# Input in four pieces, retention with values stationary, and feature turns inside the attention loops of a three-layer kernel

**Profile.** How to read it: one execution, slowest core, us unless ns; L and a number is a source line. 1 busy time by engine, 2 the same in 40 slices (tenths; PEclk the granted TensorE clock), 3 DMA queues, 4 the chain that set the end, 5 groups by cost and what they waited for, 6 DMA issues and landing times.

```text
span 1464.4 us, 19696 instructions
## 1 busy us (share of the span) xinstructions
PE 1404.9 (96%) x7313; PEld 1102.1 (75%) x7313; DVE 593.2 (41%) x1130; ACT 611.8 (42%) x1155; POOL 626.4 (43%) x345
## 2 busy tenths in 40 slices
PE   6999999999999999999999998898999999999999
PEld 5787887678778786666786687785788888888887
DVE  1104103732362244777343777978322332332000
ACT  4212222734123237888353665356343443443110
POOL 2763543564346523332335662520134444434441
PEclk9999999999999998999999999999999999999999
DMA  7553532012225420112123231102022323233230
GB/s 197 118 99 90 115 102 77 2 38 86 81 79 171 116 72 1 34 41 81 58 72 132 73 108 57 59 8 108 30 87 86 100 86 100 90 96 93 94 115 29
DMA packets 78399, 120.25 MB, mean 82 GB/s; under 512 B 8448, under 2 KB 41392, under 8 KB 77936
## 3 DMA queue, kind: packets, MB, share of 16 engines
q1 hardware_dynamic: 76096, 114.21, 26.9%
q0 software_dynamic: 2208, 4.98, 1.2%
q10 hardware_dynamic: 16, 0.00, 0.0%
HBM read 114.95 MB, written 4.19 MB: 81 GB/s over the span
## 4 chain that ended last, share of the span: by engine, by line
PE 77%; issue 8%; POOL 5%; DVE 3%; ACT 3%; DMA 2%; DVEq 1%; POOLq 1%; SPq 0%; ACTq 0%
PE psum L1685 20%; PE psum L1687 20%; PE psum L1686 20%; POOL weight_low L495 4%; PE psum L1734 3%; PE psum L1717 3%; PE psum L1697 3%; PE psum L1664 1%; PE psum L1845 1%; PE psum L2048 1%; PE psum L2024 1%; PE psum L1832 1%; ACT pair_probs L785 1%; POOL rstd L519 1%; DVEq L1412 1%
## 5 line engine op out<-in xcount | busy, mean ns | idle before, releaser
L495 POOL TENSOR_TENSOR weight_low<-weight_raw,weight_high 128x1024 fp32r<-128x1024 f32 x188 | 459.3, 2447 | 612.9 <-ACT weight_high L715 312.8
L1685 PE MATMUL psum<-act_ring,weight_high 128*128 128x512 f32 x704 | 282.8, 402 | 0.4 <-issue 0.4
L1687 PE MATMUL psum<-act_ring,weight_low 128*128 128x512 f32 x704 | 277.5, 394 | 0.0
L1686 PE MATMUL psum<-act_ring,weight_high 128*128 128x512 f32 x704 | 277.2, 394 | 0.0
L715 ACT ACTIVATE weight_high<-weight_raw 128x1024 fp32r<-128x1024 f32 x104 | 109.9, 1060 | 387.8 <-PE psum L1687 378.8
L1685 PE MATMUL psum<-weight_high,act_ring 128*128 128x512 f32 x480 | 193.4, 403 | 2.9 <-DVE odd_k L1292 2.3
L1687 PE MATMUL psum<-weight_high,act_ring 128*128 128x512 f32 x480 | 190.2, 396 | 0.0
L1686 PE MATMUL psum<-weight_low,act_ring 128*128 128x512 f32 x480 | 190.1, 396 | 0.0
L1685 PEld LDWEIGHTS psum<-act_ring,weight_high 128*128 128x128 f32 x704 | 132.6, 188 | 35.8 <-issue 5.2
L1687 PEld LDWEIGHTS psum<-act_ring,weight_low 128*128 128x128 f32 x704 | 132.4, 188 | 33.9
L1686 PEld LDWEIGHTS psum<-act_ring,weight_high 128*128 128x128 f32 x704 | 132.6, 188 | 30.7
(11 more groups left out here) (357 smaller groups left out, 2115.7 us busy)
## 6 DMA issues: line engine op xcount, KB each, us to landing
weight_raw<-in_w_ffn_in SPq DMA_DIRECT2D x88, 256.0 KB
weight_raw<-in_even_w_in SPq DMA_DIRECT2D x32, 512.0 KB
weight_raw<-in_w_in SPq DMA_DIRECT2D x24, 512.0 KB
weight_raw<-in_w_ffn_out SPq DMA_DIRECT2D x22, 512.0 KB
weight_raw<-in_odd_w_in SPq DMA_DIRECT2D x20, 512.0 KB
weight_raw<-in_even_w_out SPq DMA_DIRECT2D x8, 512.0 KB
weight_raw<-in_odd_w_in SPq DMA_DIRECT2D x16, 256.0 KB
weight_raw<-in_odd_w_out SPq DMA_DIRECT2D x8, 512.0 KB
```

Of the source, the lines that this page charges most:

```text
L495: nc.gpsimd.tensor_tensor(WL[:, r], RAW[:, r], WH[:, r].bitcast(f32), ALU.subtract).then_inc(split_ready, 1)
L1685: mm(bank, hi_l, hi_r, start=start, stop=False, skip_group_check=True)
L1686: mm(bank, hi_l, lo_r, start=False, stop=False, skip_group_check=True)
L1687: return mm(bank, lo_l, hi_r, start=False, stop=stop, skip_group_check=True)
```

**Timings so far.**

| what | before |
|---|---|
| time, median of 3 | 1466.04 us (1464.92 to 1466.94) |
| time of the profiled execution | 1466.22 us |
| its span in the profile | 1464.4 us |
| TensorE busy | 1404.9 us (96%) |
| TensorE weight loads | 1102.1 us (75%) |
| VectorE, ScalarE, GpSimd busy | 593.2, 611.8, 626.4 us |
| mean granted TensorE clock | 0.988 of full speed |

**Computes.**

```python
def even_layer(x, norm_g, w_in, b_f, gn_g, w_out):
    h = rms_norm(x, norm_g)
    u = h @ w_in
    # split into fox q, k, v, forget gate, retention q, k, v, and z
    # fox: softmax(q k^T / 8 + c_q - c_k, causal) @ v, per head of 64
    # retention: (q k^T * decay, causal) @ v, per head of 64, then a group norm
    return x + (mixed * silu(z)) @ w_out
```

**Change tried.** x is loaded in four pieces of 256 columns, each followed by a weight chunk of the first block. ScalarE preloads its table; TensorE runs eight dummy products before the first gain turn and eight more after the first two feature turns. VectorE writes the low part of the first weight chunk. The high parts of chunks 0 to 3 and the features stand in another order with the squares, and on GpSimd the row rstd stands ahead of the small split.

In retention the values become the stationary operand and the weighted scores the moving one, so the result lies with features on partitions. ScalarE copies it to SBUF, TensorE turns it back, and ScalarE takes it from PSUM as before. The turn of the last pair stands behind the scores of the first step of the forgetting attention.

In each of the three attentions the first three feature turns stand in the last two steps of the loop and the other five between the products of the output projection's first block; banks, the order of features and the order of weight rows follow from that. Eight dummy products ahead of the last layer's feature turns are gone. The same edits in the odd layer are left out below.

```diff
@@ -47,6 +47,20 @@
 FFN_ORDER = (0, 2, 1, 3)
 STEP_TILES = (1, 0, 3, 2)
 LATE_FIRST = (2, 3, 0, 1)
+FEATURE_BANKS = (6, 4, 5, 7)
+FEATURE_ORDER = {"even_y": (0, 1, 4, 5, 6, 7, 2, 3), "sec_y": (0, 1, 2, 3, 6, 7, 4, 5)}
+OUT_ROWS = {"even_out": (0, 2, 3, 1), "odd_out": (0, 1, 2, 3), "sec_out": (0, 1, 3, 2)}
+
+
+def feature_at(use, at):
+
+    return FEATURE_ORDER.get(use, range(NK))[at], FEATURE_BANKS[at % 4]
+
+
+def place_of(use, k):
+
+    return list(FEATURE_ORDER.get(use, range(NK))).index(k)
+
...
@@ -408,11 +422,9 @@
             we = w["even_w_in"][0]
             x = w["x"][0].rearrange("(t p) d -> p t d", p=P)
             sp.dma_start(ID[:, :], c["identity"]).then_inc(sem("identity"), 16)
-            chunk(0, [(0, we[0:256, 0:512])])
-            sp.dma_start(X[:, :, 0:512], x[:, :, 0:512]).then_inc(sem("x_loaded0"), 16)
-            chunk(1, [(0, we[256:512, 0:512])])
-            sp.dma_start(X[:, :, 512:D], x[:, :, 512:D]).then_inc(sem("x_loaded1"), 16)
-            for r in range(2, R):
+            for r in range(R):
+                sp.dma_start(X[:, :, 256 * r:256 * r + 256], x[:, :, 256 * r:256 * r + 256]).then_inc(
+                    sem(f"x_loaded{r}"), 16)
                 chunk(r, [(0, we[256 * r:256 * r + 256, 0:512])])
             sp.dma_start(H[:, 0:2, :], w["mem_2"][0].rearrange("(t p) d -> p t d", p=P)).then_inc(sem("mem_loaded"), 16)
             small(0, we, 1536)
...
@@ -530,9 +543,10 @@
             nc.gpsimd.memset(GAIN[:, G_HG, 4:8], 1.0).then_inc(sem("half_ready"), 1)
             pool.wait_ge(sem("half_ready"), 1)
 
-            split(0, 1)
+            pool.wait_ge(split_ready, 1)
+            split(0, 1, range(1, R))
+            rstd("even")
             small_split(0)
-            rstd("even")
             rstd("mem")
             split(CH["even_qk"] + R, 1)
...
@@ -750,13 +764,14 @@
 
             def features(use, gain, ks=range(NK)):
 
-                for k in ks:
-                    act.wait_ge(turned, AT[use] + k + 1)
+                for at in ks:
+                    act.wait_ge(turned, AT[use] + at + 1)
+                    k, bank = feature_at(use, at)
                     g = 0 if gain == G_HG and k < 4 else k
                     scale = 1.0 if gain is None else GAIN[:, gain, g:g + 1]
                     n = 2 * P if use == "mem" else T
                     dst = MEMF[:, 0, k, :] if use == "mem" else act_in(use, 0, k)
-                    nc.scalar.activation(dst, PS[:, 4 + k % 4, 0:n], ACT.Identity, scale=scale).then_inc(act_high, 1)
+                    nc.scalar.activation(dst, PS[:, bank, 0:n], ACT.Identity, scale=scale).then_inc(act_high, 1)
 
             def pair_copy(s, first):
...
@@ -849,16 +864,22 @@
 
 
             act.dma_start(GROW[:, :], w["even_norm_g"][0].rearrange("(k p) -> k p", p=P)).then_inc(sem("first_gain"), 16)
-            split(0, 1, range(1))
+            act.wait_ge(sem("half_ready"), 1)
+            nc.scalar.activation(PMAX[:, 0, 0:1], HALF[:, 0:1], ACT.Identity)
             act.wait_ge(sem("first_gain_taken"), 1)
-            features("even", G_EVEN, range(4))
-            split(0, 1, range(1, 2))
+            features("even", G_EVEN, range(2))
+            split(0, 1, range(2))
+            features("even", G_EVEN, range(2, 4))
+            split(0, 1, range(2, 3))
             features("even", G_EVEN, range(4, 6))
-            split(0, 1, range(2, 3))
-            features("even", G_EVEN, range(6, 8))
-            for t in range(NT):
+            for r in range(R):
+                act.wait_ge(sem(f"x_loaded{r}"), 16)
+            for t in range(2):
                 square("even", t, X[:, t, :], E_V[:, t, :])
             split(0, 1, range(3, 4))
+            features("even", G_EVEN, range(6, 8))
+            for t in range(2, NT):
+                square("even", t, X[:, t, :], E_V[:, t, :])
             act.wait_ge(sem("mem_loaded"), 16)
             for t in range(2):
                 square("mem", t, H[:, t, :], H[:, 2 + t, :])
@@ -887,10 +908,14 @@
                 if p < 2:
                     fox_high(p)
                 act.wait_ge(sem("ret_used"), 4 * p + 4)
-                nc.scalar.activation(H[:, :, 512 + P * p:512 + P * p + P].rearrange("p t (h d) -> p h t d", d=HD),
-                                     PS[:, 6 + p % 2, :].rearrange("p (h t d) -> p h t d", h=2, t=4),
+                nc.scalar.activation(A_PT[:, p % 2, 0, :], PS[:, 6 + p % 2, :], ACT.Copy).then_inc(sem("ret_out"), 1)
+                act.wait_ge(sem("ret_back"), p + 1)
+                nc.scalar.activation(H[:, :, 512 + P * p:512 + P * p + P],
+                                     PS[:, 6 + p % 2, :].rearrange("p (t c) -> p t c", c=P),
                                      ACT.Copy).then_inc(sem("ret_taken"), 1)
             for s in range(FOX_UNITS + 3):
+                if s == FOX_UNITS + 2:
+                    features("even_y", G_GN, range(1))
                 pair_exp(s, 0, FOX_UNITS)
                 p, t = divmod(s, 4)
                 if t == 3 and p < 2:
...
@@ -1164,7 +1194,10 @@
 
             dve.wait_ge(sem("first_gain_turned"), 1)
             v.tensor_copy(GAIN[:, G_EVEN, :], PS[:, 7, 0:NK]).then_inc(sem("first_gain_taken"), 1)
-            features("even", G_EVEN)
+            features("even", G_EVEN, range(2))
+            dve.wait_ge(high_ready, 1)
+            v.tensor_tensor(WL[:, 0], RAW[:, 0], WH[:, 0].bitcast(f32), ALU.subtract).then_inc(split_ready, 1)
+            features("even", G_EVEN, range(2, NK))
             mean("even")
             mean("mem", 2)
             spread(1, "even")
@@ -1228,9 +1261,12 @@
                 v.tensor_tensor(H[:, :, P * p:P * p + P].rearrange("p t (h d) -> p h t d", d=HD), values,
                                 per_head(RSUM[:, :]), ALU.mult).then_inc(sem("pair_done"), 1)
 
-            dve.wait_ge(sem("ret_taken"), 4)
             for s in range(FOX_UNITS + 4):
+                if s == FOX_UNITS + 3:
+                    features("even_y", G_GN, range(2))
                 pair_step(0, FOX_UNITS, s, fox_pair)
+                if s == 0:
+                    dve.wait_ge(sem("ret_taken"), 4)
                 t = s // 4
                 stat = SS[:, 8 * t:8 * t + 8]
                 if t < NT and s % 4 == 0:
...
@@ -1630,27 +1670,27 @@
                     for _ in range(8):
                         mm(PS[:, bank, :], ZERO[:, 0:P], ZERO[:, :], start=True, stop=True, skip_group_check=True)
 
-            def bank_taken(use, k):
-
-                pairs = {"even_y": 4, "odd_y": 20, "sec_y": 24}
-                if use in pairs:
-                    if k < 2:
-                        pe.wait_ge(sem("pair_pt_b") if k else sem("pair_pt"), 4 * pairs[use])
-                    else:
-                        pe.wait_ge(sem("pair_done"), pairs[use] + k - 3)
+            def bank_taken(use, at):
+
+                pairs = {"even_y": 4, "odd_y": 20, "sec_y": 24}[use]
+                if at in (1, 2):
+                    pe.wait_ge(sem("pair_pt") if at == 1 else sem("pair_pt_b"), 4 * pairs)
+                else:
+                    pe.wait_ge(sem("pair_done"), pairs if at else pairs - 1)
 
             def features(use, ks=range(NK), columns=None):
 
                 src = X if use in ("even", "odd", "sec", "ffn") else H
-                for k in ks:
+                for at in ks:
+                    k, bank = feature_at(use, at)
                     if use == "even":
-                        pe.wait_ge(sem(f"x_loaded{k // 4}"), 16)
+                        pe.wait_ge(sem(f"x_loaded{k // 2}"), 16)
                     elif columns:
                         pe.wait_ge(bank_free, 4 + OUT[columns] + (8 if k >= 4 else 4))
-                    if use in ("even_y", "odd_y", "sec_y") and k < 4:
-                        bank_taken(use, k)
-                    elif AT[use] + k >= 4:
-                        pe.wait_ge(act_low, AT[use] + k - 3)
+                    if use in ("even_y", "odd_y", "sec_y") and at < 4:
+                        bank_taken(use, at)
+                    elif AT[use] + at >= 4:
+                        pe.wait_ge(act_low, AT[use] + at - 3)
                     if use == "sec_y":
                         if k < 4:
                             pe.wait_ge(sem("hg_gated"), k + 1)
...
@@ -1676,8 +1716,15 @@
 
             def out_and_turn(name, use, nxt):
 
-                block_products(CH[name], OUT[name], True, use)
-                block_products(CH[name] + R, OUT[name] + 4, True, use,
+                def beside_turn(r, at):
+
+                    if (r, at) == (0, 2):
+                        features(use, range(3, 4))
+                    if r in (1, 2) and at == 0:
+                        features(use, range(2 * r + 2, 2 * r + 4))
+
+                block_products(CH[name], OUT[name], True, use, between=beside_turn, rows=OUT_ROWS[name])
+                block_products(CH[name] + R, OUT[name] + 4, True, use, rows=OUT_ROWS[name],
```

(85 more changed lines are left out.)

**Predicted.** TensorE, busy 96% of the span, was taken to bound the kernel. Gains of 9 (start) + 6 (retention) + 5 (seams) = 20 us, of which 19 were kept, gave 1447 us, range 1439 to 1457.

**Effect.** Run time went down by 1.5%.

The change took the median from 1465.55 us (four runs of the kernel before) to 1443.88 us (1443.32 to 1445.21, four runs). The ratio is 0.9852 with a 95% interval of 0.9835 to 0.9869: 1.5% faster, 21.7 us. The profiled execution took 1444.37 us with a span of 1442.6 us.

What follows compares the result with a forecast made beforehand.

Steps and rivals of the forecast that it cites:

- 9 us at the start: Start of the kernel: 4 us from an earlier first product plus 5 us from the wait for the row rstd.
- 6 us in retention: Retention: net gain from stationary values after the turns back and the copy, turn and copy before the first forgetting step.
- 5 us at the ends of the three attentions: Seams behind the three attentions: waits filled with feature turns and eight dummy products gone, 5 us together.
- an earlier first product: Start: first product at 10 us instead of 14.07 us, 4 us gained.
- a wait for the row rstd: Start: TensorE's 5.5 us wait for the row rstd should nearly vanish, 5 us more.
- The value products: Retention: with values stationary, 9 to 13 us for all instead of 20.8 us of TensorE.
- The turns back: Retention: four new turns back of the result, about 0.5 us each.
- The price behind it: Behind retention: copy, turn and copy ahead of the first forgetting step cost about 1.5 us.
- The reload of the decay table: Retention: the reload, now wanted sooner, may take one of the net 6 us.
- waits of 0.7 us before the last turn of a pair of heads: Seams: such waits are filled with feature turns; part of the 5 us, not sized alone.
- eight dummy products would go: Seams: eight dummy products are removed; part of the 5 us, not sized alone.
- The clock, named as the way to a slower kernel: After a seam: some 30 us of products at half clock, adding 15 us or more, near 1472 us; slower 0.03.

**Why the prediction was right.**

The forecast was 1447 us, from 9 us at the start, 6 us in retention and 5 us at the ends of the three attentions; the kernel took 1443.88 us. The main cause of the gain is that TensorE, which is busy for 96% of the span, no longer waits or works longer than needed in three places, and little behind them takes it back: by the two traces 9.7 us at the start, 6.4 us in retention less 1.4 us that it costs the forgetting attention behind it, and 6.8 us at the ends of the attentions, 21.5 us of 21.7. A higher granted clock is not the cause: in runs with a mean of 0.991 or 0.992 the old kernel took 1464.9 to 1465.4 us and the new one 1443.3 to 1445.2 us.

**The start, forecast 9 us, measured 9.7.** The forecast was 4 us from an earlier first product, with a quarter of x loaded ahead of the weights and VectorE making the first low part, and 5 us from a wait for the row rstd (the normalising factor of each token) that would nearly vanish. The first product was expected at 10 us and came at 10.22 instead of 14.07 us, and the wait of 5.5 us for the row rstd went. Not in the sum was that the products behind that wait had run at half clock (0.50 from 37.0 to 42.4 us): the eight products that spread the rstd took 2.08 us, and 1.05 us after the change. Against that stands a new wait of 0.9 us for GpSimd's low part of the next weight chunk. The sixteen dummy products of the new start were in no term either. The first four products began 0.60, 0.42 and 0.26 us apart before and 0.31, 0.23 and 0.24 us apart after, which is 0.5 us; that the dummies gave it was not shown. With the start put back alone the kernel took 1456.51 us, 11.7 us more by the ratios to the old kernel; of this some 2 us go with the clock, as the one run at a mean of 0.992 took 1454.63 us and the three at 0.987 took 1456.4 to 1457.0 us. The forecast named earlier squares and the order on GpSimd together as the reason of the 5 us; with the row rstd put back behind the low part of the small weights on GpSimd, and nothing else, 2.5 of the 5.5 us of wait returned and the kernel took 1447.33 us.

**Retention, forecast 6 us net, measured 5.0.** The value products, with the values now stationary, were forecast at 9 to 13 us and took 12.2 of busy time instead of 20.8. The turns back were put at 0.5 us each and took 0.65. The stage fell from 32.5 to 26.1 us. The price behind it, a copy, a turn and a copy, was forecast at 1.5 us ahead of the first step of the forgetting attention. It came ahead of the third: from the first to the third step's scores it is now 4.45 us instead of 3.09, so 1.36 us. The reload of the decay table, which was to take perhaps one more, shows in no wait. With the retention edit alone in the old kernel the time was 1461.96 us beside 1465.91 us, a ratio of 0.9966 or 5.0 us, with 2.9 to 7.0 us as its interval. The Trainium skill, page "TensorEngine Tiling (Array Packing)", section "When to Use Tiling", advises for a right-hand side of 64 columns to swap the stationary and the streaming operand and to tile the columns. The trace agrees that this pays: there are 64 weight loads of 135 ns where 160 of 191 ns stood. Here the swap also needed a copy and a turn back, which took back a part of the 8.6 us that the products gained.

**The ends of the attentions, forecast 5 us, measured 6.8.** This is the term of the sum that was mis-sized most. With the old ends put back alone the kernel took 1450.00 us, 5.3 us more by the ratios, and the three stretches were longer by 1.8, 1.7 and 3.1 us. The forecast named two reasons: waits of 0.7 us before the last turn of a pair of heads would be filled, and eight dummy products would go. Time without a product fell in the three stretches by 1.5, 1.0 and 0.7 us, so 3.1 of the 6.8 us; the other 3.7 us are busy time, of which the dummies are 1.9. What the forecast left out, as I read the timeline, is the run of eight feature turns with two engines' copies behind each, during which no product of the projection was under way. The timeline of the old kernel, from the last turn of a pair to the first product of the output projection:

```profile
1034.74 0.66 PE L1743 MATMUL psum<-identity,sec_pair_t 128*128 128x128 f32 x4 [0.69 <-ACT sec_pair_t L766]
1035.23 1.89 PE L1631 MATMUL psum<-zero_bf 128*128 128x512 bf16 x8
...
1036.96 1.91 PE L1664 MATMUL psum<-identity,h_tokens 128*128 128x128 f32 x16
...
1039.12 2.63 PE L1664 MATMUL psum<-identity,h_tokens 128*128 128x128 f32 x16 [0.26 <-DVE act_ring L1090]
1041.51 0.47 PE L1685 MATMUL psum<-weight_high,act_ring 128*128 128x512 f32 x1
```

From the first of these lines to the last it is 6.8 us (that this is also the sum of the three ends is chance), and 1.3 us after the change; the turns now stand elsewhere and cost their own time there. From the fifth turn on they had to keep pace with VectorE's copies and began 0.66 us apart. The weight loads of these turns in the old kernel:

```profile
1039.12 0.42 PEld L1664 LDWEIGHTS psum<-identity,h_tokens 128*128 128x128 f32 x4 [0.49 <-DVE act_ring L1090]
1039.78 0.42 PEld L1664 LDWEIGHTS psum<-identity,h_tokens 128*128 128x128 f32 x4 [0.24 <-DVE act_ring L1090]
1040.44 0.42 PEld L1664 LDWEIGHTS psum<-identity,h_tokens 128*128 128x128 f32 x4 [0.24 <-DVE act_ring L1090]
```

And one turn between products of the projection, after the change:

```profile
1020.19 0.40 PE L1734 MATMUL psum<-weight_high,act_ring 128*128 128x512 f32 x1
...
1020.42 0.60 PE L1704 MATMUL psum<-identity,h_tokens 128*128 128x128 f32 x4
...
1020.78 0.48 PE L1732 MATMUL psum<-weight_high,act_ring 128*128 128x512 f32 x1
```

The two products begin 0.59 us apart where 0.23 us is usual, so this turn costs 0.36 us. How much of the gain this pacing explains was not shown by a run. Put back in the changed kernel, the eight dummy products added 0.7 us at this place, where they fill a wait of 0.69 us. In the old order they took 1.7 us from start to start, and what leaving them out alone would gain there was not shown.

**The clock, named as the way to a slower kernel.** The forecast was some 30 us at half clock behind an end of an attention without the dummies, 15 us or more, for 1472 us in all (with the other 11 us of gains kept, 15 us would give 1470). No such fall came at that place: the profile after has 1.00 from 1008 to 1030 us. The clock did cost something elsewhere: the forgetting attention took 37.9 us at a granted clock of 0.91, and 35.9 us at 1.00 with the same instructions in it and the same wait of 2.2 us in three other kernels, the change with its start put back, with its ends of the attentions put back, and with the eight dummies put back. So 2 us of the 37.9 go with the clock. They are not the price of retention, which is seen at one clock: at 0.95 the forgetting attention took 35.8 us in the old kernel and 36.8 us with the retention edit alone. In this pair of traces the odd attention took 1.3 us less, at 0.97 instead of 0.96.

**What to carry to other kernels.**

Where one engine bounds the whole kernel, price each wait at its own stretch and ask what later stretch could take it back; here only 1.4 us were taken back, and three edits added up (9.7 + 5.0 + 6.8 us). Operands that a chain of copies has to prepare should be turned between products that do not need them yet, with the order of the products following the order in which the operands come. And when parts of a change are priced by putting them back, compare the stretches of the traces as well as the medians: with retention put back the median was 6 us above the forecast, and the largest piece of that was a slower clock 500 us behind the edit. A busy share needs the same care: dummy products, and turns that keep pace with another engine's copies, count as busy.

**What the runs showed of the hardware.**

The granted clock of TensorE fell behind short waits in some traces and not in others, with the same work. Behind the same waits of 0.78 and 1.3 us six products took 1.10 us in one kernel and 2.00 us at a granted clock of 0.50 in another; behind the same 2.25 us two pairs of products started 0.59 us apart once and 0.34 us another time. The cost is visible in whole times: four runs of one kernel took 1441.26, 1443.89, 1445.11 and 1448.13 us at mean clocks of 0.995, 0.992, 0.991 and 0.987. The Trainium skill, page "TensorE: Matmul & The Clock Gate", section "What's actually happening", says that one kernel's number of products at the lower level differs from run to run at its start; no run here shows that count at the start. Far inside a kernel the level behind equal waits differed from one kernel's trace to another's, at 246 and at 770 us; with one trace of each kernel, a difference of place within one program was not shown, only its sum in the mean clock. Whether a given program is inclined to the lower or the higher clock stayed open: the kernel with the old ends of the attentions had 0.992 to 0.994 in four runs, the one with the old start 0.987 in three of four.
